# First four row gathers of the last stage moved into the experts' program, and fewer idle products ahead of that stage

### What is the reference?

```python
u2 = x * (1 + sc2) + sh2
ffn = hier_moe(u2, ...)          # two experts for each token, weighted
x = layer_norm(DN_ALPHA * x + gt2 * ffn, ln2_g, ln2_b)
```

### What does the change do?

GpSimd's program in `experts` gets, at its end, the waits that ScalarE's program ends with (all of `scratch_y` written), and then issues the four gathers of tiles 0 and 1. `finish` issues those of tiles 2 to 8 alone. The gathered rows' buffer and the semaphores of the gathers are allocated outside of both blocks, at the same place behind the expert weights. `WARM`, the number of idle products, goes from 24 to 13.

```diff
+        s_got = [Sem(nc.alloc_semaphore(f"y_rows{t}"), 16) for t in range(NT + 1)]
...
+                late_x["y"] = nc.alloc_sbuf_tensor_at("f_y", [P, 2, NT + 1, D], F32, offset=late_x["end"])
+                late_x["end"] += 4 * 2 * (NT + 1) * D
...
             pool.wait_ge(s_x.sem, s_x.at(n + 2))
             pool.wait_ge(s_xs.sem, s_xs.at(n + 3))
+            for p in range(2):
+                pool.wait_ge(s_o[p].sem, s_o[p].at(n + 1))
+            pool.wait_ge(s_so.sem, s_so.at(n + 1))
             pool.sem_inc(s_pass, 1)
+            for t in range(2):
+                for k in range(2):
+                    nc.gpsimd.indirect_dma_start(
+                        out=late_x["y"][:, k, t, :], out_offset=None, in_=dram["y"],
+                        in_offset=bass.IndirectOffsetOnAxis(ap=route["slot"][:, k, t:t + 1], axis=0)).then_inc(s_got[t].sem, s_got[t].unit)
...
-    WARM = 24
+    WARM = 13
...
-        y = sb("f_y", [P, 2, NTT, D])
+        y = late_x["y"]
...
-        s_y = [S(f"f_y{t}", 16) for t in range(NTT)]
...
         @block.gpsimd
         def _(pool):
-            for t in range(NTT):
+            for t in range(2, NTT):
```

More of the change, by code:

```diff
@@ L213, in program @@
                 late_x = {"rows": late_x, "diagonal": late_dg, "end": aligned(nc.sbuf_base)}
-                experts(nc, a, out, dram, ident, logits, route, ew, s_rows, s_fill, tables, s_tables, late_x, s_late)
-            finish(nc, a, out, dram, ident, route, tables, s_tables, late_x, s_late, s_cache, 12)
+                late_x["y"] = nc.alloc_sbuf_tensor_at("f_y", [P, 2, NT + 1, D], F32, offset=late_x["end"])
+                late_x["end"] += 4 * 2 * (NT + 1) * D
+                experts(nc, a, out, dram, ident, logits, route, ew, s_rows, s_fill, tables, s_tables, late_x, s_late, s_got)
+            finish(nc, a, out, dram, ident, route, tables, s_tables, late_x, s_late, s_got, s_cache, 12)
 def front(nc, a, out, dram, ident, cols, silu, ga, ssq, qT, kT, v_all, at_q, at_v, s_cache):
@@ L2498, in routing, with experts @@
     return load, prepare, tokens, exponentials, sums, slots, listed, visiting, visited, s_ready, s_all, s_list
-def experts(nc, a, out, dram, ident, logits, route, ew, s_rows, s_fill, tables, s_tables, late_x, s_late):
+def experts(nc, a, out, dram, ident, logits, route, ew, s_rows, s_fill, tables, s_tables, late_x, s_late, s_got):
     with ExitStack() as ctx:
@@ L3081, in _, with finish @@
             down_last(n)
-def finish(nc, a, out, dram, ident, route, tables, s_tables, late_x, s_late, s_cache=None, cached=0):
+def finish(nc, a, out, dram, ident, route, tables, s_tables, late_x, s_late, s_y, s_cache=None, cached=0):
     NTT = NT + 1
```

### What did one profiled run look like?

The page is one execution under the profiler, slowest core; times in us unless marked ns, Lnnn a source line. Parts: engine busy times, 40 slices in busy tenths (PEclk is TensorE's granted clock), DMA queues, the critical chain, the costliest instruction groups (busy, mean ns, idle before and its releaser), DMA issues. The chain is left out here.

```text
span 1293.9 us, 22976 instructions
## 1 busy us (share of the span) xinstructions
PE 1152.9 (89%) x8115; PEld 841.4 (65%) x8116; DVE 624.5 (48%) x1172; ACT 502.7 (39%) x806; POOL 194.8 (15%) x175
## 2 busy tenths in 40 slices
PE   5999799999799989969995289999999999999585
PEld 3799787878355668628873257677777777767451
DVE  3457434433465767636645866552442542511037
ACT  3666443110355655232323236563342442511026
POOL 0000000000000001002441132331212212201055
PEclk8899899999799999879997589999999999999787
DMA  9997921239969979977565478889789788788264
GB/s 332 364 339 264 352 104 67 76 124 326 323 215 360 313 252 299 286 211 229 189 228 190 162 270 296 259 295 330 266 295 346 259 307 313 266 300 319 93 260 162
DMA packets 106438, 331.26 MB, mean 256 GB/s; under 512 B 13917, under 2 KB 24781, under 8 KB 99434
## 3 DMA queue, kind: packets, MB, share of 16 engines
q1 hardware_dynamic: 89226, 292.89, 65.6%
q0 software_dynamic: 6096, 21.24, 4.5%
q10 hardware_dynamic: 11040, 16.13, 3.4%
HBM read 300.91 MB, written 105.60 MB: 314 GB/s over the span
## 5 line engine op out<-in xcount | busy, mean ns | idle before, releaser
L585 PE MATMUL n_psA<-n_wh,u_h 128*128 128x512 f32 (+1 forms) x216 | 88.0, 407 | 0.4 <-DVE n_wl L849 0.4
L587 PE MATMUL n_psA<-n_wh,u_l 128*128 128x512 f32 (+1 forms) x216 | 85.9, 398 | 0.0
L586 PE MATMUL n_psA<-n_wl,u_h 128*128 128x512 f32 (+1 forms) x216 | 85.6, 396 | 0.0
L2959 PE MATMUL e_psG<-e_gateh,e_xTh 128*128 128x512 f32 x144 | 59.8, 415 | 14.0 <-issue 14.0
L2874 DVE SCALAR_TENSOR_TENSOR e_th<-e_th,e_psG 128x512 f32<-128x512 f32 x18 | 12.4, 687 | 123.4 <-ACT e_th L2698 123.1
L2990 PE MATMUL e_psA<-e_wgu,e_xsT 128*32 128x256 f32 x1152 | 70.2, 398 | 1.2 <-issue 0.6
L2959 PE MATMUL e_psY<-e_downh,e_hTh 128*128 128x512 f32 x136 | 57.6, 424 | 9.3 <-DVE e_hTl L2895 9.3
L1302 ACT ACTIVATE lg<-lg,mn 128x128 f32<-128x128 f32 (+7 forms) x64 | 49.6, 776 | 24.9 <-DVE mn L1241 19.6
L2990 PEld LDWEIGHTS e_psA<-e_wgu,e_xsT 128*32 128x32 f32 x1152 | 37.7, 115 | 31.1 <-issue 11.2
L2960 PE MATMUL e_psG<-e_gateh,e_xTl 128*128 128x512 f32 x144 | 57.9, 402 | 0.0
L2961 PE MATMUL e_psG<-e_gatel,e_xTh 128*128 128x512 f32 x144 | 57.8, 401 | 0.0
(11 more groups left out here) (492 smaller groups left out, 2652.9 us busy)
## 6 DMA issues: line engine op xcount, KB each, us to landing
e_wgu<-in_w_exp_gate SPq DMA_DIRECT2D x18, 2048.0 KB
e_wgu<-in_w_exp_up SPq DMA_DIRECT2D x18, 2048.0 KB
e_wd<-in_w_exp_down SPq DMA_DIRECT2D x18, 2048.0 KB, 7.9
out_k_s<-in_cache_win_k SPq DMA_DIRECT2D x8, 4088.0 KB, 24.6
out_v_s<-in_cache_win_v SPq DMA_DIRECT2D x8, 4088.0 KB, 34.6
a_wring<-in_w_ada SPq DMA_DIRECT2D x16, 1024.0 KB, 5.2
n_wr<-in_w_in SPq DMA_DIRECT2D x20, 512.0 KB, 10.2
scratch_y<-e_y ACTq DMA_DIRECT2D x36, 256.0 KB, 7.5
```

The costliest lines, as they stand in the source:

```text
L585: nc.tensor.matmul(dst, lh, rh, start=(k == 0), stop=False)
L586: nc.tensor.matmul(dst, lh, rl, start=False, stop=False)
L587: last = nc.tensor.matmul(dst, ll, rh, start=False, stop=(k == KD - 1))
L2959: nc.tensor.matmul(dst, left[H_], right[H_], start=first, stop=False)
```

### How long did it take before?

| what | value |
|---|---|
| time, median of 3 | 1286.69 us (1286.6 to 1286.93) |
| the profiled execution's own time | 1295.62 us |
| its span in the trace | 1293.9 us |
| TensorE busy | 1152.9 us (89%) |
| VectorE, ScalarE busy | 624.5 us (48%), 502.7 us (39%) |
| GpSimd busy | 194.8 us (15%) |
| mean granted TensorE clock | 0.937 of full |
| `finish`, from its first instruction to the span's end | 1238.30 to 1293.9 us |

### Faster or slower?

The kernel now needs 0.82% more time.

| | before | after |
|---|---|---|
| time, median (lowest to highest) of 8 executions each | 1289.59 us (1286.6 to 1294.33) | 1300.73 us (1295.64 to 1303.04) |
| ratio of after to before, 95% interval | | 1.0082, 1.0057 to 1.0106 |
| span of the profiled execution | 1293.9 us | 1299.1 us |
| mean granted TensorE clock | 0.937 | 0.937 |

What follows compares the result with a forecast made beforehand. The prediction took the path from the experts' block to tile 0 as the bound: +5.4 us for four gather issues, +5.9 us for 13 idle products, -8.3 us before, +3.0 us in sum, hence 1289.5 us, range 1284.5 to 1290.8.

Steps and rivals of the forecast that it cites:

- four gather issues would stand in the path: End of the experts' block: GpSimd gets through four gather issues before joining the barrier, about 5.4 us.
- GpSimd joins the barrier once it has got through its issues: End of the experts' block: after the last rows land, only the four issues, about 5.4 us, delay GpSimd's joining.
- the sum: From experts' block to tile 0: +5.4 us issues, +5.9 us idle products, -8.3 us idle products before, +3.0 us.
- the idle products would take 5.9 us: Start of the last stage: 13 idle products (26 passes) take 5.9 us up to tile 0, in place of 8.3.
- The pass of 0.227 us at the lower level: Idle products before tile 0: one pass at the lower clock takes about 0.227 us, the clock rising 6.0 us in.
- where the prediction had 6.1: Kernel before, start of the last stage: tile 0's second gather lands about 6.1 us after its issue, near 1246.4.
- The rival of a faster end: Block's end: GpSimd's sequencer passes the barrier while gathers are prepared; tile 0 starts 2 us earlier, 1284.7 us.
- The range: Whole kernel: 1284.5 to 1290.8 us, taking in the case of tile 0 starting 2 us earlier.
- the forecast: Whole kernel: 1289.5 us, 0.2% slower; chance 0.50 of slower by over 0.2%.

### Why was the prediction wrong?

**The main cause.** The change makes GpSimd the last engine to leave the experts' block, and what GpSimd does there after its last gather costs more than the gathers' issue: the drain at its program's end. From the send of the last expert rows to tile 0 the kernel takes 20.72 us in place of 12.05, +8.67 us, made up of

- 5.52 us in which GpSimd, with the rows written, starts and issues four gathers (1234.43 to 1239.95);
- 6.23 us of drain behind them (1239.95 to 1246.18), which lasts until 1.81 us after the last landing;
- less 3.05 us for the idle products (8.30 us from TensorE's start to tile 0 before, 5.25 after);
- the barriers and the clearing of semaphores behind the last drain are the same, 1.49 and 1.50 us.

The sum is +8.70 us, 0.03 us off by rounding and ScalarE's own last steps. At the end of the span 7.58 us of it are left, since before, the clock fell during the last tile's products, which took 4.65 us in that execution and 3.60 after. It was so in each trace: 4.64 us in the other one with 24 idle products, 3.60 in all those with 13, so the cut gave back some 1.05 us there too. The timed difference is 7.3 to 13.6 us; what it may hold beyond 8.7 us no trace here shows. In the experiments as well the timed ratios, taken of 1286.69 us, lie 1.4 to 4.9 us above what the traces show from the send to the end; each trace is one execution, and all are compared with the one trace of before, so why is left open.

**That four gather issues would stand in the path** was right, and well sized: 5.4 us forecast, 5.52 measured.

**That GpSimd joins the barrier once it has got through its issues** is the step that failed. The drain was left out of the sum, and it is the largest term. Four runs show its parts. With no gather moved, but GpSimd waiting for the written rows at its program's end, the drain takes 3.25 us and TensorE starts 7.04 us after the send in place of 3.75. With two early gathers of 128 rows the drain lasts 5.79 us past the last issue, with two of 32 rows 3.70 us; there, as in the changed kernel, it ends 1.7 to 1.8 us after the last landing. With a wait for the landing of the four gathers put ahead of it, the drain takes 3.58 us with all landed, and TensorE starts 17.91 us after the send in place of 15.47. So in these runs it takes 3.3 to 3.6 us with nothing under way, and with gathers under way it ends 1.7 to 1.8 us after the last landing. Of the 6.23 us the run without gathers accounts for 3.25; the other 3.0 come with the gathers under way. Whether the drain waits there for the landing itself isn't shown: if GpSimd's own work on the gathers went on until 1.4 to 1.5 us ahead of the last landing and the same 3.25 us followed, the ends would be the same, and with two gathers of 32 rows the 3.70 us are hardly more than the 3.58 with all landed.

The trace of before held the first part: a drain of 3250 ns on GpSimd's queue at 1206.1, under the line of the block. It cost nothing there, 30 us ahead of the barrier, and the views of computing instructions don't list it. The second part could not be read from it, since no gather was under way at that block's end.

**That the idle products would take 5.9 us** was nearly right, 5.25 measured: the clock rose 4.8 us after TensorE's start here, 6.0 us after it before, and 3.1 us with 13 idle products and no other change. The pass of 0.227 us at the lower level was a little long: in the kernel before 28 passes start in the 6.0 us until the clock rises, 0.21 us each. The run with 13 idle products and no other change (ratio 1.0009 to before, 0.9986 to 1.0032) also shows that before, the idle products and not the gather set tile 0's start: with 13 it starts 11.26 us after the send, when its second gather has landed (5.50 us after its issue, where the prediction had 6.1), against 12.05.

**The rival of a faster end,** a sequencer of GpSimd that passes the barrier while the gathers are being prepared, is refuted by the same drain: TensorE starts 15.47 us after the send, not 3.75. What it would have been worth shows where GpSimd leaves early as before and SyncE loads as many bytes at the same moment with plain loads: TensorE starts while they still arrive, 5.64 us after the send, and tile 0 at 10.46, 1.6 us earlier than before; the timed ratio, 1.0011 (0.999 to 1.0033), shows no gain. Those loads fetched neighbouring rows and not each token's own, so this is a measure and not a cure.

**The range,** 1284.5 to 1290.8 us, held that faster end and, above the forecast, only an issue or idle products that were somewhat mis-sized. Against 1286.69 us the measured ratio means 1297.2 us (1286.69 x 1.0082); the median after was 1300.73 us, beside 1289.59 for the kernel before.

On the issue itself, the Trainium skill, page "DMA: Bandwidth & Descriptors", section "SWDGE vs HWDGE vs iDMA", says that a DMA issued from GpSimd has its descriptors computed by a program on GpSimd's cores, and one issued from SyncE or ScalarE by dedicated hardware, with a faster setup. The traces agree that the issue is shorter there: 0.94 us for each gather on GpSimd, and 1.77 us for four plain loads on SyncE. What computes the descriptors they don't show.

### What carries over to other kernels?

Before work is put at the end of an engine's program, look at what that engine does to leave the block: read the rows under the block's own line, where a drain stands that the timeline doesn't show. An engine that is done early pays for its drain out of sight; hand it the last thing to do, and issue, landing and drain all stand in front of everybody's next stage. A transfer meant to run ahead of a barrier belongs on a queue whose engine doesn't wait for it, as SyncE didn't for its loads here (their issue alone, 1.77 us, stood in the path), or behind the barrier, where its landing holds only its reader.

### What was not expected of the hardware?

- GpSimd's drain at the end of the block that had issued gathers took 3.25 us with nothing under way (in the kernel before and with the waits alone) and 3.58 us right behind four landed ones; ScalarE's took 8 ns at the same place. TensorE's took 4.39 us in the kernel before, but it began at 1229.5, while the last products were running, and ended with them near 1233.9. In three earlier blocks, without gathers, GpSimd's took 0.22, 0.58 and 1.75 us. What it does in that time, and whether it is the gathers that make it long, wasn't tried.
- A drain with gathers under way ended 1.81, 1.72 and 1.73 us after the last landing (four of 128 rows, two of 128, two of 32). Whether the landing itself is what it waits for stays open. SyncE's loads under way didn't hold its drain (0.12 us).
